# Hybrid decoder step: the recurrence's last gates and scans placed among the heads' first four chunks

**Trace summary.** How to read it: one execution, slowest core, us unless ns; L and a number is a source line. 1 busy time by engine, 2 the same in 40 slices (tenths; PEclk the granted TensorE clock), 3 DMA queues, 4 the chain that set the end, 5 groups by cost and what they waited for, 6 DMA issues and landing times.

```text
span 2850.5 us, 41049 instructions; the slowest of 8 cores (2847.2 to 2850.5 us)
## 1 busy us (share of the span) xinstructions
PE 2621.4 (92%) x14608; PEld 1247.1 (44%) x14608; DVE 1386.3 (49%) x2439; ACT 815.0 (29%) x1390; POOL 331.9 (12%) x498
## 2 busy tenths in 40 slices
PE   6899999865998999999999999998659989999997
PEld 2444444422444444444444444443235544444443
DVE  2333255675666354442444144466756655443426
ACT  3301115654444211111220101255545431101013
POOL 0000001242223000000000000022332210000000
PEclk9999999986999999999999999999779989999998
DMA  7422030023003533231212132100310144131203
GB/s 175 75 46 45 16 54 1 1 45 55 1 1 52 96 67 76 59 60 23 45 23 45 23 60 38 17 1 4 61 32 1 31 75 78 53 72 47 45 1 123
DMA packets 36614, 129.76 MB, mean 46 GB/s; under 512 B 8512, under 2 KB 8896, under 8 KB 28736
## 3 DMA queue, kind: packets, MB, share of 16 engines
q0 software_dynamic: 16640, 90.86, 19.1%
q1 hardware_dynamic: 19776, 36.27, 4.1%
HBM read 199.99 MB, written 17.98 MB: 76 GB/s over the span
## 4 chain that ended last, share of the span: by engine, by line
PE 82%; DVE 7%; ACT 5%; issue 4%; POOL 1%; DMA 0%; DVEq 0%; ACTq 0%; SPq 0%; POOLq 0%
PE ps L569 20%; PE ps L574 19%; PE ps L595 19%; PE ps L943 4%; PE ps L733 4%; PE ps L615 3%; PE ps L620 3%; PE ps L761 3%; PE ps L638 2%; PE ps L499 2%; DVE xn L1365 2%; DVE l_xc L1802 1%; DVE l_xc L1831 1%; PE ps L899 1%; PE ps L904 1%
## 5 line engine op out<-in xcount | busy, mean ns | idle before, releaser
L569 PE MATMUL ps<-xn,r 128*128 128x512 bf16 (+1 forms) x3040 | 615.1, 346 | 9.9 <-DVE xn L1365 7.4
L1388 DVE TENSOR_TENSOR f_h<-f_sg,ps 128x512 bf16<-128x512 f32 (+1 forms) x380 | 226.7, 597 | 794.8 <-PE ps L574 733.4
L574 PE MATMUL ps<-xn,r 128*128 128x512 bf16 (+1 forms) x3040 | 610.2, 344 | 0.0
L1031 ACT ACTIVATE f_sg<-ps 128x512 f32<-128x512 f32 (+1 forms) x380 | 199.1, 525 | 1267.2 <-PE ps L569 1149.5
L595 PE MATMUL ps<-f_h,f_r 128*128 128x512 bf16 (+1 forms) x3040 | 551.0, 344 | 1.1 <-DVE x L1410 0.9
L1410 DVE SCALAR_TENSOR_TENSOR x<-ps,x 128x512 f32<-128x512 f32 (+1 forms) x560 | 328.2, 599 | 212.1 <-PE ps L595 203.2
L569 PEld LDWEIGHTS ps<-xn,r 128*128 128x128 bf16 x3040 | 262.9, 99 | 300.3 <-issue 24.6
L574 PEld LDWEIGHTS ps<-xn,r 128*128 128x128 bf16 x3040 | 265.1, 98 | 288.8 <-issue 3.3
L595 PEld LDWEIGHTS ps<-f_h,f_r 128*128 128x128 bf16 x3040 | 261.0, 98 | 288.7 <-issue 1.7
L733 PE MATMUL ps<-xn,r 128*128 128x512 bf16 (+1 forms) x640 | 139.4, 376 | 38.6 <-ACT t_h L1292 9.9
L1365 DVE SCALAR_TENSOR_TENSOR xn<-x,vec,rs 128x512 bf16<-128x512 f32 (+1 forms) x240 | 156.8, 711 | 36.1 <-ACT rs L1003 36.1
(11 more groups left out here) (203 smaller groups left out, 2354.9 us busy)
## 6 DMA issues: line engine op xcount, KB each, us to landing
r<-wgu POOLq DMA_DIRECT2D x44, 1024.0 KB, 15.7
f_r<-wdn POOLq DMA_DIRECT2D x44, 512.0 KB, 10.1
r<-win POOLq DMA_DIRECT2D x8, 1024.0 KB, 13.3
s_F<-sCT SPq DMA_DIRECT2D x16, 512.0 KB, 5.1
oCT<-s_F SPq DMA_DIRECT2D x16, 512.0 KB, 2.8
yT<-x SPq DMA_DIRECT2D x4, 2048.0 KB, 8.8
x<-xT SPq DMA_DIRECT2D x3, 2048.0 KB, 13.4
r<-wlr POOLq DMA_DIRECT2D x4, 1024.0 KB, 13.2
```

Of the source, the lines that this page charges most:

```text
L569: i = pe.e.matmul(pg[:, 0:n], lhsT=wt[:, kc, jj * 128:(jj + 1) * 128], rhs=xn[:, kc, c0:c0 + n], start=(kc == 0), stop=(kc == NKC - 1))
L574: i = pe.e.matmul(pu[:, 0:n], lhsT=wt[:, kc, 256 + jj * 128:256 + (jj + 1) * 128], rhs=xn[:, kc, c0:c0 + n], start=(kc == 0), stop=(kc == ...
L1031: act.e.activation(out=sg[u % 2][:, 0:n], in_=ps[(b0 + 2 * u) % 7][:, 0:n], func=AF.Silu).then_inc(act.done, act.tick("sg", l, f, g, u))
L1388: dve.e.tensor_tensor(out=hg[:, jl, c0:c0 + n], in0=sg[u % 2][:, 0:n], in1=ps[(b0 + 2 * u + 1) % 7][:, 0:n], op=ALU.mult).then_inc(dve.don ...
```

**Timings so far.**

| what | value |
|---|---|
| median of 3 runs | 2852.15 us |
| the profiled execution's own time | 2851.62 us |
| its span on the slowest core | 2850.5 us |
| TensorE matmul busy | 2621.4 us (92%) |
| VectorE busy | 1386.3 us (49%) |
| ScalarE busy | 815.0 us (29%) |
| GpSimd busy | 331.9 us (12%) |
| chain that ended last | TensorE 82%, VectorE 7%, ScalarE 5% |

**Computes.**

```python
def mixer(u, W, l, st):
    """Parallel head groups: mLSTM (4 heads) and RG-LRU (8 channel blocks) on the same normalised input."""
    ...
    z = u @ W['w_in'][l]
    q, k, v, o, ig, fg, xr, yg = jnp.split(z, SPLITS, axis=-1)
    ...
    h = h * lax.rsqrt(jnp.mean(h * h, axis=-1, keepdims=True) + EPS) * W['g_mlstm_out'][l].astype(f32).reshape(H, dh)
    h_m = (jax.nn.sigmoid(o.astype(f32)).reshape(B, T, H, dh) * h).reshape(B, T, D_MLSTM)
    ...
    log_a = -LRU_C * r * jax.nn.softplus(-W['lru_lambda'][l].astype(f32))
    a = jnp.exp(log_a)
    b_in = jnp.sqrt(-jnp.expm1(2.0 * log_a)) * (i * xc)
    A, Hc = lax.associative_scan(linear_scan_combine, (a, b_in), axis=1)
    h_l = Hc + A * h0[:, None]
    h_l = h_l * lax.rsqrt(jnp.mean(h_l * h_l, axis=-1, keepdims=True) + EPS) * W['g_lru_out'][l].astype(f32)
    y_l = h_l * jax.nn.gelu(yg.astype(f32))
    mix = jnp.concatenate([h_m, y_l], axis=-1).astype(u.dtype) @ W['w_out'][l]
    return mix, (C, n, m, new_h, new_buf)

def trunk(x, W, states):
    for l in range(DEPTH):
        x = x + 0.5 * swiglu(rmsnorm(x, W['g_ff1'][l]), ...)
        x = x + mixer(rmsnorm(x, W['g_mix'][l]), W, l, st)
        x = x + 0.5 * swiglu(rmsnorm(x, W['g_ff2'][l]), ...)
```

**Change tried.** ScalarE's decays, VectorE's scans, gate products and outputs, and GpSimd's products and squares of tiles r and e move from the end of the tail into chunks 0 to 3 of the heads; so do TensorE's two recurrence norms (chunks 2 and 3). The gate rows of tile 0 and the fourth head's query and key of tile 0 come earlier. The queries and keys of tile 1 all go to the end of chunk 3, behind `lru_over`, since their buffer (`h_qk1`) now lies in the recurrence's memory. Both halves of the output weights are loaded at chunk 4. In every chunk, VectorE takes the state update first, then the mask and the value product, and then the columns of the chunk before. Other buffers change places, with one copy for each layer of those that share the weight ring. The arithmetic stays the same.

```diff
--- before.py
+++ after.py
@@ -252,22 +252,21 @@
     dce = rsm[:, 108:108 + H * 17].rearrange("p (h j) -> p h j", h=H)
     assert top[0] <= tail_h, (top[0], tail_h)
 
-    top[0] = tail_h
+    top[0] = lru0
     qk.append(SB("h_qk1", [128, 2, H, 512], BF16))
-    stw = SB("h_sw", [128, H, 128], BF16)
-    sig = [SB(f"h_so{i}", [128, 512]) for i in range(2)]
-    hmt = SB("h_hm", [128, H, 128], BF16)
-    hn = SB("h_hn", [128, H, 128])
-    C = SB("h_C", [128, H, 129])
-    Cb = SB("h_Cb", [128, H, 129], BF16)
-    gml = SB("h_gml", [128, 512])
-    pcol = [SB(f"h_pc{i}", [128, 6, H]) for i in range(2)]
+    WO = [SB(f"h_wo{i}", [128, NKC, 512], BF16) for i in range(2)]
     nT = SB("h_nT", [128, H, NSQ])
     nTo = SB("h_nTo", [128, H, NSQ])
     ewb = SB("h_ewb", [64, H, NSQ], BF16)
-    WO = SB("h_wo", [128, NKC, 512], BF16)
-    assert top[0] <= keep, (top[0], keep)
-
+    assert top[0] <= lru_small
+
+    stw, sig, hmt, hn = [], [], [], []
+    for l in range(DEPTH):
+        top[0] = r8_at + (l * RING + 17) % NR8 * NKC * 1024
+        stw.append(SB(f"h_sw{l}", [128, H, 128], BF16))
+        sig.append([SB(f"h_so{l}_{i}", [128, 512]) for i in range(2)])
+        hmt.append(SB(f"h_hm{l}", [128, H, 128], BF16))
+        hn.append(SB(f"h_hn{l}", [128, H, 128]))
     top[0] = yl_end
     qd = [SB(f"s_qd{i}", [128, 16 * 65], BF16) for i in range(3)]
     qn = SB("s_qn", [128, H, 64], BF16)
@@ -668,12 +673,12 @@
             pe_tail_down(l, t, range(2, NKC))
         q, r, e = NTL - 3, NTL - 2, NTL - 1
         pe_tail_down(l, e, range(NKC))
+        pe_norm((l, "mix"), r)
         for cc in range(4):
             pe_lru_gates(l, q, cc)
-        pe_norm((l, "mix"), r)
         pe_gate_rows(l, 0)
+        pe_qk(l, 0, 0)
         pe_norm((l, "mix"), e)
-        pe_qk(l, 0, 0)
         for cc in range(4):
             pe_lru_in(l, r, cc)
         pe_lru_norm(l, q)
@@ -681,13 +686,11 @@
         for cc in range(4):
             pe_lru_in(l, e, cc)
         pe_qk(l, 0, 2)
+        pe_qk(l, 0, 3)
         for cc in range(4):
             pe_lru_gates(l, r, cc)
         for cc in range(4):
             pe_lru_gates(l, e, cc)
-        pe_qk(l, 0, 3)
-        pe_lru_norm(l, r)
-        pe_lru_norm(l, e)
 
     def pe_gate_rows(l, t):
         c0, n = TILES[t]
@@ -704,6 +707,8 @@
 
     def next_heads(t, s):
 
+        if t == 0:
+            return range(H) if s == 3 else []
         if t == NTL - 2:
             return [2 * s, 2 * s + 1] if s < 2 else []
         return [s]
@@ -862,8 +869,12 @@
             if t < NTL - 1:
                 if s == 0:
                     pe_gate_rows(l, t + 1)
-                for h in next_heads(t, s):
+                for h in next_heads(t, s) if t > 0 else []:
                     pe_qk(l, t + 1, h)
+            if c == 2:
+                pe_lru_norm(l, NTL - 2)
+            if c == 3:
+                pe_lru_norm(l, NTL - 1)
             if t > 1 and s == 1:
                 pe_norm((l, 1), t - 2)
             if c == NCH - 1:
@@ -880,6 +891,9 @@
                 pe_upd(l, c)
                 if c > 0:
                     pe_hT(l, c - 1)
+            if t == 0:
+                for h in next_heads(t, s):
+                    pe_qk(l, t + 1, h)
             if t < NTL - 1 and s == 3:
                 pe_gate_cols(l, t + 1)
         pe_hT(l, NCH - 1)
@@ -930,12 +944,9 @@
     def pe_out(l, t, m):
 
         c0, n = TILES[t]
-        wt = R8[w_out(l) % NR8] if m < 4 else WO
+        wt = WO[m // 4]
         pt = turn3(l, "out", t, m)
-        if m < 4:
-            pe.wait_ge(*r8_has(w_out(l)))
-        else:
-            pe.wait_ge(d_wo.done, 16 * (l + 1))
+        pe.wait_ge(d_wo[m // 4].done, 16 * (l + 1))
         pe.wait_ge(*bank3_freed(l, "out", t, m))
         pe.wait_ge(act.done, act.at("mix", l, min(4 * t + 3, NCH - 1)))
         pe.wait_ge(dve.done, dve.at("yl", l, t, 3))
@@ -1110,17 +1131,11 @@
             act_lru_copy(l, e, cc)
             act_lru_gelu(l, e, cc)
         act_q(l, 0, 2)
+        act_q(l, 0, 3)
         for cc in range(4):
             act_lru_gates(l, r, cc)
         for cc in range(4):
             act_lru_gates(l, e, cc)
-        for cc in range(4):
-            act_lru_decay(l, r, cc)
-        act_q(l, 0, 3)
-        for cc in range(4):
-            act_lru_decay(l, e, cc)
-        act_lru_root(l, r)
-        act_lru_root(l, e)
 
     def act_gate_rows(l, t):
 
@@ -1236,22 +1251,31 @@
         act_gate_rows(l, 0)
 
     def act_heads(l):
-        lru_over(act, l)
-        act_gate_exps(l, 0)
+        r, e = NTL - 2, NTL - 1
         act_gate_cols(l, 0)
         for c in range(NCH):
             c0, n, t, lo, s = chunk(c)
             if c > 0:
                 act_factor(l, c - 1)
+            if c == 0:
+                act_lru_decay(l, r, 0)
             act_out_gate(l, c)
             act_ktok(l, c)
+            if c in (0, 1):
+                act_lru_decay(l, r, c + 1)
             act_out_gate2(l, c)
+            if c == 1:
+                act_lru_decay(l, r, 3)
+            if c == 2:
+                for cc in range(4):
+                    act_lru_decay(l, e, cc)
+                act_lru_root(l, r)
             if t < NTL - 1:
                 if s == 0:
                     act_gate_rows(l, t + 1)
-                for h in next_heads(t, s):
+                for h in next_heads(t, s) if t > 0 else []:
                     act_q(l, t + 1, h)
-                if s == 3:
+                if s == 3 and t > 0:
                     act_gate_exps(l, t + 1)
                     act_gate_cols(l, t + 1)
             if t > 1 and s == 1:
@@ -1261,6 +1285,13 @@
             act_num_squares(l, c)
             if 0 < c < NCH - 1:
                 act_mix(l, c - 1)
+            if c == 3:
+                act_lru_root(l, e)
+                act_gate_exps(l, 1)
+                lru_over(act, l)
+                for h in next_heads(t, s):
+                    act_q(l, 1, h)
+                act_gate_cols(l, 1)
             if t > 1 and s == 0:
                 act_square((l, 1), t - 2)
         act_factor(l, NCH - 1)
@@ -1498,15 +1531,16 @@
         q, r, e = NTL - 3, NTL - 2, NTL - 1
         for m in range(NKC):
             dve_tail_down(l, e, m)
+        for kc in range(NKC):
+            dve_norm((l, "mix"), r, kc)
         for cc in range(4):
             dve_gated(l, q, cc)
-        for kc in range(NKC):
-            dve_norm((l, "mix"), r, kc)
-        dve_scan(l, q, 0)
         dve.wait_ge(pe.done, pe.at("downt", l, e, NKC - 1))
         dve.e.memset(R2[:], 0.0).then_inc(dve.done, dve.tick("R2z", l))
         dve.e.memset(mref[:, 0:1], 0.0).then_inc(dve.done, dve.tick())
+        dve_scan(l, q, 0)
         dve_scan(l, q, 1)
+        dve_gate_sums(l, 0)
         for kc in range(NKC):
             dve_norm((l, "mix"), e, kc)
         dve_conv(l, r, 0)
@@ -1514,9 +1548,10 @@
         dve_k(l, 0, 0)
         dve_conv(l, r, 1)
         dve_scan(l, q, 3)
+        dve_gate_rows(l, 0)
         for cc in range(4):
             dve_gate_out(l, q, cc)
-        dve_gate_sums(l, 0)
+        dve_gate_decays(l, 0)
         for cc in range(4):
             dve_yl(l, q, cc)
         dve_conv(l, r, 2)
@@ -1525,25 +1560,11 @@
         for cc in range(4):
             dve_conv(l, e, cc)
         dve_k(l, 0, 2)
+        dve_k(l, 0, 3)
         for cc in range(4):
             dve_gated(l, r, cc)
         for cc in range(4):
             dve_gated(l, e, cc)
-        dve_gate_rows(l, 0)
-        for cc in range(4):
-            dve_scan(l, r, cc)
-        dve_k(l, 0, 3)
-        for cc in range(4):
-            dve_scan(l, e, cc)
-        dve_sample_steps(l, e)
-        for cc in range(4):
-            dve_gate_out(l, r, cc)
-        for cc in range(4):
-            dve_gate_out(l, e, cc)
-        for cc in range(4):
-            dve_yl(l, r, cc)
-        for cc in range(4):
-            dve_yl(l, e, cc)
 
     def dve_gate_sums(l, t):
 
@@ -1744,26 +1765,52 @@
 
     def dve_heads(l):
         v = dve.e
-        lru_over(dve, l)
-        dve_gate_decays(l, 0)
+        r, e = NTL - 2, NTL - 1
         for c in range(NCH):
             c0, n, t, lo, s = chunk(c)
+            if c > 0:
+                dve_C(l, c - 1)
             dve_mask(l, c)
+            if c == 0:
+                dve_scan(l, r, 0)
+            dve_vw(l, c)
             if c > 0:
                 dve_columns(l, c - 1)
-                dve_C(l, c - 1)
-            dve_vw(l, c)
+            if c == 3:
+                for cc in range(4):
+                    dve_yl(l, r, cc)
+            if t < NTL - 1:
+                for h in next_heads(t, s) if t > 0 else []:
+                    dve_k(l, t + 1, h)
             if c > 0:
                 dve_hmt(l, c - 1)
+            if c == 0:
+                dve_scan(l, r, 1)
+            if c == 1:
+                dve_scan(l, r, 2)
+                dve_scan(l, r, 3)
+            if c == 2:
+                for cc in range(4):
+                    dve_gate_out(l, r, cc)
```

(127 more changed lines are left out.)

20 lines of the change are left out of this document (9 added, 11 removed).

**Estimate beforehand.** TensorE was taken to bound the kernel nearly everywhere (92% of the span) except the seam, a cross-engine chain. Merging would give 28 to 40 us in two layers, clock and state update a few more: 38 us taken, 2814 us, range 2796 to 2836.

**After the run.** The kernel now needs 0.74% more time.

The changed kernel takes 2874.16 us (median; before 2852.23 us in the same runs), ratio 1.0074 with a 95% interval of 1.0048 to 1.0099. It is 22 us slower where 38 us faster was forecast.

A forecast was written before the change was run, and what follows sets the result against it.

The forecast's parts named there:

- What bounds the seam: Between tile 0's last query and key and the heads: TensorE nearly idle 30.5 us in a cross-engine chain; up to 61 us removable.
- How tightly the merged stretch packs: Seam plus about four chunks: all four engines near 45 us, fixed order on each, so 58 to 64 us.
- the 77.5 us that it set out from: Seam and the stretch of about four chunks after it, before the change: 30.5 + 47 us.
- 14 to 20 us a layer: Gain claimed from merging seam and first chunks, 28 to 40 us in two layers.
- The new order on VectorE: In each chunk: the earlier state update shortens the loop; with the clock's earlier recovery, a few us more gain.
- The gathered queries and keys: Tile 1's, behind the recurrence's end: little TensorE work left to fill chunks 0 to 2; part of the 58 to 64 us.
- The clock: Granted clock, 0.54 in the seam and 0.94 behind it, should recover earlier; with the state update, a few us more.
- The way that the prediction called the strongest against it: Scans and decays delay chunks, merged stretch 80 us and more, tiles 1 to 3 lose: 2862 us; slower by over 0.2%: 0.06.

**Why the prediction was wrong.**

**What bounds the seam: right.** The prediction said that TensorE stands nearly idle for 30.5 us a layer between the last queries and keys and the heads, in a chain of the recurrence's decay (ScalarE), product (GpSimd), scan (VectorE) and square (GpSimd). That chain was there, and the change does start the heads 30.0 us earlier in layer 0 (VectorE's first mask of scores at 674.5 us, before at 704.5).

**How tightly the merged stretch packs: wrong.** The change lays the recurrence's last steps among chunks 0 to 3 of the heads. The prediction added up the busy times of seam and first four chunks (44 to 47 us on each of three engines), saw that a fixed order doesn't allow 47, and guessed 58 to 64 us. The four merged chunks take 76.2 us in layer 0 and 73.6 us in layer 1. Its terms were off as well: it added what the engines did in a 40 us window to a seam of 30.5 us, and the merged stretch holds 42.3 us of VectorE and 38.1 of ScalarE, not 47 and 45; and the 77.5 us that it set out from are 73.4 us (from the last query and key at 672.2 to the mask of chunk 4 at 745.6 us). So less work took longer.

The guess treated the stretch as work to be packed. The stretch is two chains of dependences, the heads' and the recurrence's, each passing from engine to engine, and every engine runs its instructions in program order: ScalarE's decay stood behind a factor of the heads that waited for the small values (columns) that VectorE makes for it, and these stood behind a scan that waited for the decay before. VectorE was busy 42.3 of 76.2 us. From the last query and key on (662.5 us) to chunk 4, ScalarE waited 19.4 us for VectorE's columns, GpSimd 23.5 us for ScalarE's decays and VectorE 16.9 us for GpSimd's products.

With the recurrence taken out of the chunks and put ahead of them again, and all else as changed, the kernel took 2874.0 us, merged 2873.9. So the merging was worth nothing in the changed kernel where 14 to 20 us a layer were forecast: all 30 us of the earlier start were given back as waits. In the kernel with the order of the later chunks restored, taking the decays ahead of the factors, the same work, brought 9.5 us (2854.8 to 2845.3).

The Trainium skill, in Perfetto Trace Analysis, section Tensor Engine Instruction (MATMUL, LD_WEIGHTS), says of ScalarE, VectorE and GpSimd that they are strict FIFO. The traces agree: while ScalarE waits 9.3 us for the columns in chunk 2, the decays of tile e stand behind it with their inputs there since 673 us. The same page of the Trainium skill, section Optimization Strategy, says that interleaving stretches in which different engines are the limit may improve the time. As the change had it, that brought 0 us, and 9.5 us more came from the decays' place alone.

**The new order on VectorE: wrong in its sign, and the main cause of the outcome.** The prediction gave the earlier state update "a few us more" of gain. The change let VectorE take the state update first in each chunk, and the columns and the copies of the next tile's keys in new places. This order alone, on the kernel before, cost 16.0 us (2867.2 against 2851.1 us). With the old order put back from chunk 4 on in the changed kernel, 19.1 of the 22 us returned (2873.9 to 2854.8), 14.7 of them in chunks 4 to 16 by the masks (170.0 to 162.7 and 162.6 us); for the other 4.4 no run shows a cause.

The larger part, 11.4 us with the key copies alone put back, is these copies, which the change put ahead of the head product (VectorE's scaling of the chunk's result): VectorE waits up to 5.3 us for the last key matmul, with the head product behind it, and TensorE's numerator waits for that product, 7.2 us in chunks 4 to 17 of layer 0, where before it did not wait for it, and 3.0 us with the copies put back. The rest came back with the columns, which the change puts behind the value product, and so behind a matmul of the same chunk: the factor that ScalarE makes from them and the output gate's exponential come late, and TensorE waits 3.8 us in layer 0 for the bank that the exponential frees, before 1.2 us and with the old order again 1.3. The prediction looked only at what moved forward in VectorE's order, and not at what every item behind it would now have to wait for.

**The gathered queries and keys: right in kind, not priced.** The prediction had them as "part of" its 58 to 64 us. The change took the four queries and keys of the second tile, one in each of chunks 0 to 3, together behind chunk 3. Alone on the kernel before this cost 11.5 us (2863.1 against 2851.6 us): in layer 0 chunks 0 to 2 fell from 31.8 to 26.4 us, and chunk 3 rose from 9.3 to 20.8 us. Each product holds TensorE for 3.6 us, and chunks 0 to 2 became 1.8 us shorter apiece without one, so it had filled a wait there for the rest.

**The clock: small.** The prediction hoped for an earlier return of the granted clock. It stood at 0.54 in the seam before and at 0.75 over the merged stretch, still a mean between its two levels (1.0 for 2.4 GHz, 0.5 for 1.2 GHz), while TensorE was busy 49 of 76 us. 0.54 over 40 us and 0.75 over 76 us are some 37 and 38 us at the lower level: the same, spread wider.

**The sum.** By the masks the changed kernel's 22 us are 14.3 us in the later chunks of both layers (6.9 and 7.4), where VectorE's order is the cause, and 8.8 us up to chunk 4 (5.1 and 3.7), where the gathered keys and the merging meet; behind layer 1 0.8 us come back. The single edits don't add up to that: order 16.0, gathering 11.5 and merging 0 make 27.5 us. One reason shows: with the keys gathered, chunks 0 to 3 have no key copies to wait for, and with the new order they then take 46.7 us, with the old one 47.1, while without the gathering the new order makes them 3.3 us longer. Gate exponentials came earlier too, and TensorE's wait of 6.5 us for them in layer 0 is gone; that bought no time of its own where the recurrence stands ahead of the heads, as TensorE's first scores come at 703.67 us there and at 703.74 us before.

That merging is worth nothing holds for the kernel as changed. With the old order from chunk 4 on, the merged kernel is only 3.2 us over the one before, less than the gathering costs alone; what merging is worth there was not run. Nor was the old order in chunks 0 to 3, so how much of the ring is the merging's and how much the late columns' stays open.

The way that the prediction called the strongest against it, 2862 us by scans that delay the chunk and reordered chunks that lose a little, is what happened, and with 2874 us it was still set too low.

**What to carry to other kernels.**

- When two chains are laid into the same instruction streams, don't add up busy times. Write the order down for each engine and follow one item round: if an item that waits stands ahead of an item that feeds what it waits for, the chains run behind each other and an earlier start buys nothing.
- In a loop paced by one engine, rank each instruction of the helper engines by when its own input comes. A copy whose input is the last matmul of the turn belongs behind everything that can run without it.
- Matmuls that seem free to move may be the filler of the loop's waits (gathering four products cost 11.5 us). Change the order and the place in separate kernels: here a good edit could hide behind a bad one, since the merge with the later chunks' order restored and the decays early took 2845.3 us, 5.8 us less than before.

**What the runs showed of the hardware.**

VectorE's scan over 128x512 takes 1.28 us by itself. In the changed kernel's merged stretch three of the four scans of tile r in a layer take 2.10 to 2.22 us, each begun while a GpSimd product runs; before it was one in four. Timeline of the changed kernel:

```profile
680.00 1.28 DVE L1878 TENSOR_TENSOR_SCAN l_xc<-l_gr,l_hp,l_xc 128x512 f32<-128x512 f32 x1 [4.83 <-POOL l_xc L2056]
...
699.15 1.27 POOL L2008 TENSOR_TENSOR h_so<-h_so,rs 128x512 f32<-128x512 f32 x1
699.28 2.22 DVE L1878 TENSOR_TENSOR_SCAN l_xc<-l_gr,l_hp,l_xc 128x512 f32<-128x512 f32 x1 [3.56 <-POOL l_xc L2056]
```

That is 0.8 to 0.9 us for each scan, some 1.8 us more a layer for the two scans that weren't slowed before. No run isolates it. With the decays early, a scan begins at 693.92 us, ahead of a GpSimd product that starts at 694.70, and keeps its 1.28 us; the product takes 1.56 us, where in the rows above it takes 1.27. The Trainium skill, in Trainium Architecture — The Big Picture, section What this means for kernel authors, says that VectorE and GpSimd share a port pair in SBUF under an exclusive lock. The trace agrees in kind: the second scan above lengthens by 0.94 us, and GpSimd's product still had 1.14 us to run when it began.
